# The norms of the first block taken in two halves of the tokens, with weights held in the ring

### What is the reference?

```python
x = x + _rmsnorm(_mixer_sublayer(_rmsnorm(x, norm_mix_pre), ...), norm_mix_post)
h = _rmsnorm(x, norm_mem_pre)
x = x + _rmsnorm(_memory_cross_attention(h, mem, ...), norm_mem_post)   # 256 memory rows, 4 heads
h = _rmsnorm(x, norm_ffn_pre)
x = x + _rmsnorm(_swiglu(h, w_gate_up, w_down), norm_ffn_post)          # d_ff = 2816
return second_block(x, ...)                                             # two hybrid layers
# _rmsnorm(x, g) = x * rsqrt(mean(x*x, -1) + eps) * g
```

### Which lines change?

At the three joints of the first block (mixer output to memory queries, memory output to feed-forward, feed-forward output to the first hybrid layer) the last output tiles (four, four and one) are computed for tokens 0 to 255 and then for tokens 256 to 511. So is the next stage's first group. The first pass does not give its weight slots back (hold); the second reads the same slots again. Sums of squares, totals, roots, spreads, residuals and splits go by halves too, and TensorE's part of the first half's norm stands inside the second pass. After the feed-forward group the gate and up tiles take six PSUM banks in turn where they took two.

```diff
-    def product(o, name, hi, lo, nk, ks=None, cols=P, more=False, ready=None):
+    def product(o, name, hi, lo, nk, ks=None, cols=P, more=False, ready=None, part=slice(0, T), hold=False, start=True):
         nonlocal blocks
         for k in ks or range(nk):
...
                 pe.wait_ge(*at(*ready(k)))
             w = slice(b * P, b * P + cols)
             ends = b == BLOCKS - 1 or (k == nk - 1 and not more)
-            mm(o, m.WH[:, u % RING, w], hi(k), k == 0, False)
-            mm(o, m.WH[:, u % RING, w], lo(k), False, False)
-            last = mm(o, m.WL[:, u % RING, w], hi(k), False, k == nk - 1)
-            names = [name] if k == nk - 1 else []
-            if ends:
+            mm(o, m.WH[:, u % RING, w], hi(k)[:, part], k == 0 and start, False)
+            mm(o, m.WH[:, u % RING, w], lo(k)[:, part], False, False)
+            last = mm(o, m.WL[:, u % RING, w], hi(k)[:, part], False, k == nk - 1)
+            names = [name] if k == nk - 1 and name else []
+            if ends and not hold:
                 last.then_inc(*unit(("unit read", u), *names))
             elif names:
                 last.then_inc(*tile(*names))
...
         nonlocal turn
         turn += 1
-        b = marks.bank[name] = turn % 2
+        b = marks.bank[name] = rotation[turn % len(rotation)]
         if b in bank_free:
             pe.wait_ge(*at(*bank_free[b]))
         bank_free[b] = then
...
     def dense(name, then, hi, lo, nk, n=T, cols=P, more=False, ready=None):
         o = next_bank(name, then)
-        product(o[0:cols, 0:n], name, hi, lo, nk, cols=cols, more=more, ready=ready)
+        product(o[0:cols, 0:n], name, hi, lo, nk, cols=cols, more=more, ready=ready, part=slice(0, n))
     def group(names, frees, hi, lo, nk, ready, between=None):
...
                 product(ps[2 + i][:, :], names[i], hi, lo, nk, ks=[k], more=True, ready=ready if i == 0 else None)
                 if between and i == 0 and k == nk - 1:
                     between()
+    def tail_tiles(which, tiles, hi, lo, nk, between):
+        nonlocal blocks
+        first = blocks
+        for h in range(2):
+            blocks = first
+            for j in tiles:
+                o = next_bank(("y", which, j, h), ("y copied", which, j, h))
+                for k in range(nk):
+                    product(o[:, 0:HALF], ("y", which, j, h), hi, lo, nk, ks=[k], part=half(h), hold=h == 0,
+                            more=nk == 4 and j % 2 == 0)
+                    if (h, j, k) in between:
+                        between[h, j, k]()
+    def group_halves(names, frees, hi, lo, nk, ready, between=None):
+        nonlocal blocks
+        first = blocks
+        for h in range(2):
+            blocks = first
+            for k in range(nk):
+                for i in range(4):
+                    if h == 0 and k == 0 and frees[i]:
+                        pe.wait_ge(*at(*frees[i]))
+                    product(ps[2 + i][:, half(h)], names[i] if h else None, hi, lo, nk, ks=[k], more=True, part=half(h),
+                            hold=h == 0, start=h == 0, ready=(lambda k: ready(k, h)) if i == 0 else None)
+                    if between and i == 0:
+                        between(h, k)
...
-    for j in range(4, KD):
-        dense(("y", "mix", j), ("y copied", "mix", j), m.A_hi, m.A_lo, KD)
-    total(("mixpost",), ("memrows", "mean"))
-    spread(("memrows",), 48, ("pt copied", 7, 6), nt=2)
+    tail_tiles("mix", range(4, KD), m.A_hi, m.A_lo, KD, {
+        (0, 5, 3): lambda: spread(("memrows",), 48, ("pt copied", 7, 6), nt=2),
+        (1, 4, 3): lambda: half_total("mixpost", 0, ("memrows", "mean"), ("mixpost", 0, "sum")),
+        (1, 5, 6): lambda: half_spread("mixpost", 0, 44, ("memrows", "rstd")),
+    })
     for j in range(4):
         dense(("km", j), ("km scaled", j), m.M_hi, m.M_lo, KD, n=NM, ready=(lambda k: ("mem lo", k)) if j == 0 else None)
-        if j == 1:
-            spread(("mixpost",), 44, ("memrows", "rstd"))
-    group([("qm", h) for h in range(4)], [("y copied", "mix", j) for j in range(4)], m.A_hi, m.A_lo, KD,
-          lambda k: ("mempre lo", k), between=lambda: total(("mempre",), ("mixpost", "mean")))
+        if j == 0:
+            half_total("mixpost", 1, None, ("mixpost", 1, "sum"))
+        if j == 2:
+            half_spread("mixpost", 1, 44, ("mixpost", 0, "rstd"))
+    group_halves([("qm", h) for h in range(4)], [("y copied", "mix", j) for j in range(4)], m.A_hi, m.A_lo, KD,
+                 lambda k, h: ("mempre lo", k, h),
+                 between=lambda h, k: total(("mempre",), ("mixpost", 1, "mean")) if (h, k) == (1, KD - 1) else None)
...
-    for j in range(4, KD):
-        dense(("y", "mem", j), ("y copied", "mem", j), m.MA_hi, m.MA_lo, 4, more=j % 2 == 0)
-    total(("mempost",), ("mempre", "mean"))
-    spread(("mempost",), 44, ("mem o lo", 3))
-    group([("ffn gate", 0), ("ffn up", 0), ("ffn gate", 1), ("ffn up", 1)],
-          [("y copied", "mem", j) for j in range(4)], m.A_hi, m.A_lo, KD,
-          lambda k: ("ffnpre lo", k), between=lambda: total(("ffnpre",), ("mempost", "mean")))
-    spread(("ffnpre",), 36, ("mempost", "rstd"))
+    tail_tiles("mem", range(4, KD), m.MA_hi, m.MA_lo, 4, {
+        (1, 5, 1): lambda: half_total("mempost", 0, ("mempre", "mean"), ("mempost", 0, "sum")),
+        (1, 7, 1): lambda: half_spread("mempost", 0, 44, ("mem o lo", 3)),
+    })
+    rotation = [0, 1, 2, 4, 3, 5]
+    for b, name in ((2, ("ffn gate scaled", 0)), (4, ("ffn gate scaled", 1)), (3, ("ffn up gated", 0)),
+                    (5, ("ffn up gated", 1))):
+        bank_free[b] = name
+    turn = 5
+    def ffn_norms(h, k):
+        if (h, k) == (0, 1):
+            half_total("mempost", 1, None, ("mempost", 1, "sum"))
+        elif (h, k) == (0, 5):
+            half_spread("mempost", 1, 44, ("mempost", 0, "rstd"))
+        elif (h, k) == (1, 7):
+            total(("ffnpre",), ("mempost", 1, "mean"))
+    group_halves([("ffn gate", 0), ("ffn up", 0), ("ffn gate", 1), ("ffn up", 1)],
+                 [("y copied", "mem", j) for j in range(4)], m.A_hi, m.A_lo, KD,
+                 lambda k, h: ("ffnpre lo", k, h), between=ffn_norms)
     for j in range(2, KF):
         dense(("ffn gate", j), ("ffn gate scaled", j), m.A_hi, m.A_lo, KD)
+        if j == 2:
+            spread(("ffnpre",), 36, ("mempost", 1, "rstd"))
         dense(("ffn up", j), ("ffn up gated", j), m.A_hi, m.A_lo, KD)
-    for j in range(KD):
+    rotation, turn = [0, 1], 0
+    for j in range(KD - 1):
         dense(("y", "ffn", j), ("y copied", "ffn", j), m.D_hi, m.D_lo, KF,
               ready=(lambda k: ("down lo", k)) if j == 0 else None)
-    total(("ffnpost",), ("ffnpre", "mean"))
-    spread(("ffnpost",), 44, ("ffnpre", "rstd"))
+    tail_tiles("ffn", [KD - 1], m.D_hi, m.D_lo, KF, {
+        (1, 7, 3): lambda: half_total("ffnpost", 0, ("ffnpre", "mean"), ("ffnpost", "sum")),
+        (1, 7, 14): lambda: half_spread("ffnpost", 0, 44, ("ffnpre", "rstd")),
+    })
+    def in_norms(h, k):
+        if (h, k) == (0, 1):
+            half_total("ffnpost", 1, None, ("ffnpost", "sum"))
+        elif (h, k) == (0, 6):
+            half_spread("ffnpost", 1, 44, ("ffnpost", 0, "rstd"))
     def hybrid(L):
-        group([("xbc", L, j) for j in range(4)],
-              [("ffn up gated", 1)] * 4 if L == 0 else [("pairs done", L - 1)] * 4, m.A_hi, m.A_lo, KD,
-              lambda k: ("in lo", L, k))
+        if L == 0:
+            group_halves([("xbc", L, j) for j in range(4)], [("ffn up gated", KF - 1)] * 4, m.A_hi, m.A_lo, KD,
+                         lambda k, h: ("in lo", L, k, h), between=in_norms)
+        else:
+            group([("xbc", L, j) for j in range(4)], [("pairs done", L - 1)] * 4, m.A_hi, m.A_lo, KD,
+                  lambda k: ("in lo", L, k))
...
+    def tail_copy(which, Y, j, h, whole):
+        tag = which + "post"
+        s.wait_ge(*at("y", which, j, h))
+        copy(Y[:, j, half(h)], bank("y", which, j, h)[:, 0:HALF]).then_inc(*done(("y copied", which, j, h)))
+        s.wait_ge(*(at(tag, h, "add", j - 2) if j - 2 >= whole else at(tag, "add", j - 2)))
+        s.wait_ge(*done.now)
+        s.activation(m.SQ[:, j % 2, half(h)], Y[:, j, half(h)], ACT.Square).then_inc(*done((tag, h, "square", j)))
...
+    def input_halves(which, Y, tag, gain, whole):
+        for j in range(whole, KD):
+            tail_copy(which, Y, j, 0, whole)
+        if which == "mix":
+            rstd(("memrows",), 0, NM)
+        tail_copy(which, Y, whole, 1, whole)
+        if which == "mem":
+            tail_copy(which, Y, whole + 1, 1, whole)
+        half_rstd(which + "post", 0)
+        if which == "mem":
+            tail_copy(which, Y, whole + 2, 1, whole)
+        ks = iter(range(KD))
+        for j in range(whole + (3 if which == "mem" else 1), KD):
+            half_hi(tag, which, gain, next(ks), 0)
+            tail_copy(which, Y, j, 1, whole)
+        for k in ks:
+            half_hi(tag, which, gain, k, 0)
```

(179 more changed lines are left out.)

### What does the profiler show before the change?

How to read it: one execution, slowest core, us unless ns; L and a number is a source line. 1 busy time by engine, 2 the same in 40 slices (tenths; PEclk the granted TensorE clock), 3 DMA queues, 4 the chain that set the end, 5 groups by cost and what they waited for, 6 DMA issues and landing times.

```text
span 2032.0 us, 21658 instructions
## 1 busy us (share of the span) xinstructions
PE 1801.5 (89%) x8472; PEld 1448.4 (71%) x8472; DVE 1206.4 (59%) x1766; ACT 449.0 (22%) x985; POOL 1124.1 (55%) x509
## 2 busy tenths in 40 slices
PE   6787889897878999999797999998969799999795
PEld 5566658786657888888576887776847688787684
DVE  6688882366576655500675666656267666665724
ACT  2120220122231111000131343321022233431201
POOL 7455336776445888888474323364836532335570
PEclk9889999998988999999898999998979899999897
DMA  4222112222111222223121011121212111111111
GB/s 172 93 77 69 52 42 88 98 75 71 65 60 52 104 94 94 104 104 104 62 94 62 32 42 42 42 73 52 101 43 85 62 42 42 42 43 63 62 52 41
DMA packets 41460, 142.21 MB, mean 70 GB/s; under 512 B 4624, under 2 KB 6800, under 8 KB 41232
## 3 DMA queue, kind: packets, MB, share of 16 engines
q1 hardware_dynamic: 36288, 132.14, 18.8%
q10 hardware_dynamic: 5072, 8.71, 1.2%
HBM read 137.16 MB, written 3.67 MB: 69 GB/s over the span
## 4 chain that ended last, share of the span: by engine, by line
PE 66%; DVE 27%; ACT 4%; issue 2%; DMA 1%; ACTq 0%; DVEq 0%
PE bank L261 64%; DVE X L1118 2%; DVE SUMS L1118 2%; DVE XS L1124 2%; PE bank L265 2%; DVE AL L1124 2%; DVE G L1124 2%; DVE ACV L1124 2%; DVE SC L1210 1%; DVE T L1208 1%; DVE OL L1124 1%; DVE UP L1118 1%; ACT AH L751 1%; ACT PR L824 1%; DVE ST L1124 1%
## 5 line engine op out<-in xcount | busy, mean ns | idle before, releaser
L244 POOL TENSOR_TENSOR WH<-RAW,ONES 128x1024 fp32r<-128x1024 f32 x252 | 485.4, 1926 | 837.8 <-PE bank L261 834.2
L261 PE MATMUL bank<-AH,WH 128*128 128x512 f32 (+1 forms) x1368 | 574.1, 420 | 90.4 <-DVE AL L1124 62.7
L247 POOL TENSOR_TENSOR WL<-RAW,WH 128x1024 fp32r<-128x1024 f32 x252 | 639.3, 2537 | 19.8
L261 PE MATMUL bank<-AL,WH 128*128 128x512 f32 (+1 forms) x1368 | 555.1, 406 | 0.0
L261 PE MATMUL bank<-AH,WL 128*128 128x512 f32 (+1 forms) x1368 | 554.2, 405 | 0.0
L261 PEld LDWEIGHTS bank<-AH,WH 128*128 128x128 f32 (+1 forms) x1368 | 269.0, 197 | 170.1 <-DVE AL L1124 37.5
L261 PEld LDWEIGHTS bank<-AL,WH 128*128 128x128 f32 (+1 forms) x1368 | 269.9, 197 | 60.4 <-issue 4.1
L261 PEld LDWEIGHTS bank<-AH,WL 128*128 128x128 f32 (+1 forms) x1368 | 268.4, 196 | 61.9
L1118 DVE TENSOR_TENSOR SUMS<-SUMS,SQ 128x512 f32<-128x512 f32 (+1 forms) x62 | 90.6, 1461 | 106.9 <-ACT SQ L757 100.9
L261 PE MATMUL bank<-OH,WH 128*128 128x512 f32 x256 | 104.6, 408 | 23.7 <-DVE TCV L1124 14.6
L261 PE MATMUL bank<-OH,WL 128*128 128x512 f32 x256 | 102.9, 402 | 0.0
(11 more groups left out here) (256 smaller groups left out, 2703.5 us busy)
## 6 DMA issues: line engine op xcount, KB each, us to landing
RAW<-ws_dram SPq DMA_DIRECT2D x252, 512.0 KB, 3.2
X<-x_dram ACTq DMA_DIRECT2D x8, 256.0 KB, 10.7
out_dram<-X ACTq DMA_DIRECT2D x8, 256.0 KB, 2.0
bias_rows<-ROW ACTq DMA_DIRECT2D x8, 192.0 KB, 1.9
STRIP<-bias_rows ACTq DMA_DIRECT2D x1, 1024.0 KB, 5.4
memX<-mem_dram ACTq DMA_DIRECT2D x1, 1024.0 KB, 4.8
CON<-con_dram ACTq DMA_DIRECT2D x1, 680.0 KB, 9.0
LPARS<-lpar_dram ACTq DMA_DIRECT2D x1, 110.0 KB, 11.6
```

Source lines behind the costliest of these rows:

```text
L244: gp.tensor_tensor(m.WH[:, j, :], m.RAW[:, j, :], m.ONES[:, 0:1].to_broadcast([P, BLOCKS * P]), ALU.mult).then_inc(marks.sems["unit_hi_mad ...
L247: gp.tensor_tensor(m.WL[:, j, :], m.RAW[:, j, :], m.WH[:, j, :].bitcast(F32), ALU.subtract).then_inc(marks.sems["unit_split"], 1)
L261: return pe.matmul(o, l, r, start=start, stop=stop, skip_group_check=True)
```

### How long did it take before?

| what | before |
|---|---|
| median of three runs | 2033.7 us |
| profiled execution: its own time, its span | 2033.74 us, 2032.0 us |
| TensorE matmul busy | 1801.5 us (89%), 8472 instructions |
| VectorE busy | 1206.4 us (59%), 1766 instructions |
| GpSimd busy | 1124.1 us (55%), 509 instructions |
| ScalarE busy | 449.0 us (22%) |
| chain that ended last | PE 66%, DVE 27%, ACT 4%, issue 2% |

### What was expected?

The prediction took TensorE to wait for VectorE where the change acts. Gains of 15, 22 and 18 us at the three joints and 2 us for six banks made 57 us, giving 1977 us, between 1950 and 2003.

### Faster or slower?

Run time went up by 0.69%.

The changed kernel took 2046.07 us, the median of 19 runs, against 2028.69 us for the kernel before in the same rounds: ratio 1.0069, with a 95% interval of 1.0047 to 1.0091; the two medians are 17.4 us apart. The profiled execution took 2046.07 us, with a span of 2044.6 us, 12.6 us over the span before.

What follows compares the result with a forecast made beforehand.

Steps and rivals of the forecast that it cites:

- a held ring stops GpSimd for a while, which helps VectorE first and is paid back later: At the joints: stopping GpSimd first helps VectorE, and the put-off work comes when the slots come free; no separate size given.
- VectorE's larger operations keep their total length: VectorE's chains at the joints: halving leaves the larger operations' total length unchanged, while two roots become four or so short chains.
- 15 us at the joint to the memory queries: Gain of 15 us, as memory keys already cover part of the chain and GpSimd must make eight units after the hold.
- 22 us at the joint to the feed-forward: Gain of 22 us after the memory output: half of what VectorE's chain exposes and part of TensorE's late group.
- 2 us for six banks: Gain of 2 us from six banks in rotation.
- 18 us at the joint to the hybrid layer: Gain of 18 us: most of the 15.8 us by which TensorE's group finishes late, and a few of VectorE.
- TensorE does about 11 us more, in 500 matmuls made into pairs: Some 500 matmuls become pairs at 0.022 us extra each, about 11 us, most of it under VectorE's chain.
- the way to the other side: All four slots held: GpSimd falls behind, delays VectorE operations by 2 us, TensorE awaits weights: 2045 us; slower had chance 0.04.

### Why the forecast of 57 us was wrong

The main cause: the change holds weight slots, at the joint to the memory queries all four, while the last tiles and the first pass of the next group are computed. GpSimd, which splits the weights, stands still during that time (13.5 us at this joint, where its longest pause had been 6.5 us), and works through the put-off units while VectorE makes the roots and the new input. A VectorE operation that takes both inputs from SBUF waits there for a GpSimd operation to end, so the chain that the change meant to hide got longer: this joint took 100.8 us instead of 84.6 us. Cutting GpSimd's work on the weight units of the three joints to 8 of 1024 columns (called GpSimd light below) turned the change from 0.7% slower into 17.2 us faster (1979.83 us without it, 1962.64 us with it), and the hold alone, added to the kernel before in whole tiles, cost 0.8% (1.0054 to 1.0111) and made this joint 11.05 us longer.

The size had a second cause. The forecast gave the three joints 55 us, but TensorE was idle at them for 45.2 us in all in the kernel before, and for 18.2 us with GpSimd light. Most of what the change was to hide was GpSimd's disturbance. With GpSimd light the change cut the 18.2 us to 5.7 us.

- **Said: a held ring stops GpSimd for a while, which helps VectorE first and is paid back later.** This is the step that failed: the sum mentioned the units that GpSimd has to make after the hold, but gave them no price. The pause came when VectorE had little to do (busy 6.0 us of 13.5), and the payback came on its chain. At the first joint VectorE's chain for the new input had 18.5 us of GpSimd in 35.1 us before, and 33.9 us in 54.1 us after. The Trainium skill, "SBUF — State Buffer", section "Who interferes with whom", says that VectorE and GpSimd share a port pair as an exclusive lock, and that a VectorE instruction with two SBUF inputs contends with a GpSimd instruction that reads SBUF. The traces agree: 0.42 us operations took 2.0 to 2.5 us, each ending 0.3 us after a GpSimd operation. At the other two joints the hold had less to add: the last tiles hold two and three slots there, and GpSimd's longest pause was 18.2 and 15.5 us in the kernel before already, 20.9 and 18.2 us after.
- **Said: VectorE's larger operations keep their total length.** True alone, near enough: with GpSimd light, 16 residual additions of 256 columns took 6.8 us, and 8 of 512 columns took 5.5 us in the kernel before. Beside GpSimd it is false, because a short operation waits as long as a long one. Those 16 additions took 16.1 us with GpSimd at work, and 8 whole ones 11.1 us.
- **Said: 15 us at the joint to the memory queries.** It became 16.2 us longer. The forecast took TensorE's waits for low halves, 33.4 us over the joints, as VectorE's own length. With GpSimd light in the kernel before they were 11.2 us, so two thirds were disturbance, which halving does not remove. With GpSimd light this joint took 72.8 us before the change already (TensorE busy for 69.2 of a stretch of 73.4 us), and halving gained 4.1 us.
- **Said: 22 us at the joint to the feed-forward and 2 us for six banks.** The traces show 5.2 us together, and the kernel before with the six banks alone shows 4.9 us in the same stretch, so that halving gained next to nothing here. The main cause does not explain this miss, since the gain was no larger with GpSimd light (4.8 us). The term was too large for what there was to fill: TensorE was already busy for 22.95 of the 33 us of VectorE's chain, in a row that the forecast had read. Over the whole kernel the time with the banks alone did not differ from before (0.9964 to 1.0022).
- **Said: 18 us at the joint to the hybrid layer.** With GpSimd at work neither gain nor loss is shown. The last stretch, with this joint and the hybrid layers, took 1079.26 us, 2.5 us more than before; but in the three traces that have this joint in whole tiles (the kernel before, and the same with the banks or with the hold alone) it took anything from 1074.99 to 1081.52 us. With GpSimd light it became 8.2 us shorter, in one trace each. So GpSimd's work took this gain away. The 18 us were more than TensorE's idle time at this joint, 14.3 us before and 6.8 us with GpSimd light.
- **Said: TensorE does about 11 us more, in 500 matmuls made into pairs.** It has 498 more, and is busy 4.2 us longer.
- **Said, as the way to the other side: GpSimd works without a pause, delays VectorE, and TensorE waits for weights, 2045 us.** The time came within 1.1 us of this, in part by luck: 2045 us was meant as 11 us over a kernel of 2033.7 us, and the change measured 17.4 us over one of 2028.69 us. The first half is what happened. The last part is not: no wait of TensorE in these joints is for GpSimd. The mechanism was named and priced, and a slower kernel given a chance of 0.04, though the order of the splits could have been followed from the ring's four slots.

The rival account, that in-order waits between TensorE and VectorE made the loss whatever GpSimd does, fell with GpSimd light: the same program order was then faster than the kernel before, and a wait of TensorE for a sum went from 9.4 us to 0.8 us. Another order in the first joint, with TensorE's total later and VectorE's memory keys earlier, removed the 9.4 us wait with GpSimd at work, but a wait of 10.0 us for the keys took its place, and the kernel stayed at 1.0082 (1.0053 to 1.0112). It was one arrangement; that no other order would help was not shown. Putting only the first joint back to whole tiles gave 0.9958 (0.9936 to 0.9981). What the two extra roots and the smaller matmuls cost by themselves was not measured.

### What carries over to other kernels?

Before a producer's buffers are held longer, ask when the producer will do the work that it can't do meanwhile, and on whose chain. Where two engines exclude each other, the length of a chain is counted in operations that meet the other engine, not in microseconds of its own work, so cutting operations in half beside a busy neighbour can make the chain longer: 16 half additions took 16.1 us here where 8 whole ones had taken 11.1 us. Before a gain is forecast, add up how long the waiting engine is idle where the change acts. A wait that a trace shows is worth hiding only after its own cause is known: cheapen the disturbing engine's work in the kernel before, and see what wait is left.

### What was not expected of the hardware?

The size of an operation hardly matters to what it loses: operations of 4 columns, 0.17 us alone, took up to 2.2 us beside GpSimd, and those of 256 columns, 0.42 us alone, up to 2.5 us. Not every VectorE operation is hit, though. In the run where only the hold was added to the kernel before, VectorE scaled the four query tiles out of PSUM while GpSimd split weights without a pause (VectorE's timeline, then GpSimd's):

```profile
513.34 2.48 DVE L1121 TENSOR_TENSOR qM<-bank,RSTD 128x512 f32<-128x512 f32 x4 [5.73 <-ACT RSTD L754]
```

```profile
512.58 1.90 POOL L244 TENSOR_TENSOR WH<-RAW,ONES 128x1024 fp32r<-128x1024 f32 x1
514.55 2.37 POOL L247 TENSOR_TENSOR WL<-RAW,WH 128x1024 fp32r<-128x1024 f32 x1
```

Four operations with one input in PSUM took 2.48 us, with no delay: one took 0.68 us, and additions of 512 columns with both inputs in SBUF took 0.69 us in the same run while GpSimd stood still. Beside GpSimd such operations with both inputs in SBUF took up to 2.8 us in the kernel before. The Trainium skill, "SBUF — State Buffer", section "Who interferes with whom", says that a VectorE instruction with at most one SBUF input does not contend with GpSimd, outside the modes in which it uses both ports. The trace agrees for these four. One SBUF input is not always enough: in the root with the hold alone, two TENSOR_SCALAR operations of 4 columns, with one input, in SBUF, took 1.88 us together, against 0.37 us with GpSimd light.
